# A gated pooling and linear-attention layer: products of two token tiles, and of w_out's two column blocks, interleaved step by step on one stationary matrix

## The edit

Products of the stages in `TWIN` are made in twos. For q, k, gg, pv, pg, mgp, wpo and mgg the two are the two token tiles with the same weight block; for wo they are the two column blocks of w_out with the same token block. The 8 steps of both go alternately, so that two matmuls in a row have the same stationary matrix, and TensorE waits for both banks ahead of the first. q and k are renumbered (head and tile change places) to fit. The list of stages keeps single entries; wo's two now stand next to each other in it. At the start, x's squares 0 to 5 come first, and then the first transposes; the copies of the transposed x move from ScalarE to VectorE; and the loads of `wal` and `w_up` on GpSimd's queue move from ahead of w_ada to behind the loads of v1 and q.

```diff
--- before.py
+++ after.py
@@ -16,6 +16,8 @@
 NP = 4
 NSLOT = 5
 NYO = 5
+
+TWIN = ("q", "k", "gg", "pv", "pg", "mgp", "wpo", "mgg", "wo")
 
 NACC = 7
 EPS = 1e-6
@@ -60,7 +62,7 @@
 def rows_out(p, s):
 
     late = ([("fs", p, s - 1)] if s else []) + ([("fy", p, s - 2)] if s > 1 else [])
-    return [[("wo", p, 2 * s)], [("wo", p, 2 * s + 1)] + late]
+    return [[("wo", p, 2 * s), ("wo", p, 2 * s + 1)], late]
 
 
 def middle(p):
@@ -119,10 +121,11 @@
 
 def all_stages():
     out = []
-    for a in range(2):
-        for s in range(4):
-            out += [("xs", 0, 4 * a + s), ("xm", 0, 4 * a + s)]
-        out += [("xb", 0, 4 * a + i) for i in range(4)]
+    for s in range(8):
+        out += [("xs", 0, s), ("xm", 0, s)]
+        if s == 5:
+            out += [("xb", 0, i) for i in range(4)]
+    out += [("xb", 0, 4 + i) for i in range(4)]
     for j in range(8):
         out += [("ada", 0, j), ("mod", 0, j)] + ([("vc", 0, j - 1)] if j else [])
     out += [("vc", 0, 7)] + [("v", 0, i) for i in range(NACC)]
@@ -368,8 +371,20 @@
                     m = pe.matmul(bk(key), lhsT=slot[:, k, j * 128:(j + 1) * 128], rhs=rhs3[:, k, :], start=(k == 0), stop=(k == 7))
                 m.then_inc(S[key[0] + "_ps"], 1)
 
+            def product2(st, p, i, slot, j, rhs):
+
+                for k in range(8):
+                    for a in range(2):
+                        m = pe.matmul(bk((st, p, i + a)), lhsT=slot[:, k, j * 128:(j + 1) * 128], rhs=rhs[a][:, k, :], start=(k == 0), stop=(k == 7))
+                        if k == 7:
+                            m.then_inc(S[st + "_ps"], 1)
+
             for key in order:
                 st, p, i = key
+                if st in TWIN and i % 2:
+                    continue
+                if st in TWIN:
+                    taken(pe, (st, p, i + 1))
                 if st == "vc":
                     sl = slot_ready(pe, 0, "v0")
                     pe.wait_ge(S["mod"], i + 1)
@@ -424,15 +439,14 @@
                         m = pe.matmul(bk(key), lhsT=hT[s // 4][:, k, (s % 4) * 128:(s % 4 + 1) * 128], rhs=sl[:, k, :], start=(k == 0), stop=(k == 7))
                     m.then_inc(S["v_ps"], 1)
                 elif st in ("q", "k"):
-                    a, h = divmod(i, 4)
-                    product(key, slot_ready(pe, p, st), h, hT[a])
+                    product2(st, p, i, slot_ready(pe, p, st), i // 2, hT)
                 elif st in ("gg", "pv", "pg", "mgp", "mgg"):
-                    j, a = divmod(i, 2)
+                    j = i // 2
                     if st == "pv" and p == 0:
                         pe.wait_ge(S["fold_sb"], 8 * (j // 4) + 8)
-                        product(key, fold[j // 4], j % 4, hT[a])
+                        product2(st, p, i, fold[j // 4], j % 4, hT)
                     else:
-                        product(key, slot_ready(pe, p, f"{st}{j // 4}"), j % 4, hT[a])
+                        product2(st, p, i, slot_ready(pe, p, f"{st}{j // 4}"), j % 4, hT)
                 elif st == "fold":
                     b, k = divmod(i, 8)
                     sl = slot_ready(pe, 0, f"wpt{b}")[:, :, :].rearrange("p k n -> p (k n)").rearrange("p (c d) -> p c d", d=D)
@@ -448,9 +462,9 @@
                         m = pe.matmul(bk(key), lhsT=sc_bc[:, k, :], rhs=sl[:, k, :], start=(k == 0), stop=(k == 7))
                     m.then_inc(S["ga_ps"], 1)
                 elif st == "wpo":
-                    j, a = divmod(i, 2)
+                    j = i // 2
                     pe.wait_ge(S["yp"], 16 * p + 16)
-                    product(key, slot_ready(pe, p, f"wpo{j // 4}"), j % 4, ypool[a])
+                    product2(st, p, i, slot_ready(pe, p, f"wpo{j // 4}"), j % 4, ypool)
                 elif st == "wgo":
                     a, j = divmod(i, 8)
                     pe.wait_ge(S["ot_sb"], 8 * p + 4 * a + 4)
@@ -458,23 +472,25 @@
                 elif st == "wo":
                     s, cb = divmod(i, 2)
                     pe.wait_ge(S["mrg"], 16 * p + 8 * (s // 4) + 8)
-                    sl = slot_ready(pe, p, f"wo{cb}")
+                    sl = [slot_ready(pe, p, f"wo{c}") for c in range(2)]
                     if p == 0:
-                        pe.wait_ge(S["wog"], 8 * cb + 8)
+                        pe.wait_ge(S["wog"], 16)
                     for k in range(8):
-                        m = pe.matmul(bk(key), lhsT=t1[s // 4][:, k, (s % 4) * 128:(s % 4 + 1) * 128], rhs=sl[:, k, :], start=(k == 0), stop=(k == 7))
-                    m.then_inc(S["wo_ps"], 1)
+                        for c in range(2):
+                            m = pe.matmul(bk((st, p, i + c)), lhsT=t1[s // 4][:, k, (s % 4) * 128:(s % 4 + 1) * 128], rhs=sl[c][:, k, :], start=(k == 0), stop=(k == 7))
+                            if k == 7:
+                                m.then_inc(S["wo_ps"], 1)
                 elif st == "kt":
-                    pe.wait_ge(S["k_sb"], 8 * p + 4 * (i // 4) + 4)
+                    pe.wait_ge(S["k_sb"], 8 * p + 8)
                     pT = bk(key).bitcast(BF16)[:, 0:512].rearrange("p (h t) -> p h t", t=128)
                     for h in range(4):
-                        m = pe.transpose(out=pT[:, h, :], in_=kinv[:, 4 * (i // 4) + h, c4], identity=ident[:, :])
+                        m = pe.transpose(out=pT[:, h, :], in_=kinv[:, 2 * h + i // 4, c4], identity=ident[:, :])
                     m.then_inc(S["kt_ps"], 1)
                 elif st == "sc":
-                    pe.wait_ge(S["q_sb"], 8 * p + 4 * (i // 4) + 4)
+                    pe.wait_ge(S["q_sb"], 8 * p + 8)
                     pS = bk(key).rearrange("p (h t) -> p h t", t=128)
                     for h in range(4):
-                        m = pe.matmul(pS[:, h, :], lhsT=kinv[:, 4 * (i // 4) + h, c4], rhs=qd[:, 4 * (i // 4) + h, c4], start=True, stop=True)
+                        m = pe.matmul(pS[:, h, :], lhsT=kinv[:, 2 * h + i // 4, c4], rhs=qd[:, 2 * h + i // 4, c4], start=True, stop=True)
                     m.then_inc(S["sc_ps"], 1)
                 elif st == "o":
                     pe.wait_ge(S["sc_sb"], n)
@@ -485,7 +501,7 @@
                     for h in range(4):
                         hs = slice(h * 256, (h + 1) * 256)
                         pe.matmul(pO[:, hs], lhsT=scs[i % 2][:, h, :], rhs=vtok[:, i, hs], start=True, stop=False)
-                        m = pe.matmul(pO[:, hs], lhsT=qd[:, 4 * (i // 4) + h, c4], rhs=S_bf[:, h, :], start=False, stop=True)
+                        m = pe.matmul(pO[:, hs], lhsT=qd[:, 2 * h + i // 4, c4], rhs=S_bf[:, h, :], start=False, stop=True)
                     m.then_inc(S["o_ps"], 1)
                 elif st == "d":
                     pe.wait_ge(S["kt_sb"], n)
@@ -511,10 +527,6 @@
                 if st == "xs":
                     act.wait_ge(x_in[i], 16 * (p + 1))
                     act.activation(out=xn[i], in_=xt[i % 2] if p else x0[i], func=AF.Square, accum_out=xss[:, i:i + 1]).then_inc(S["x_sq"], 1)
-                elif st == "xb" and p == 0:
-                    a, kp = divmod(i, 4)
-                    act.wait_ge(S["xb_ps"], n)
-                    act.copy(out=hT[a][:, 2 * kp:2 * kp + 2, :], in_=bk(key).bitcast(BF16).rearrange("p (k t) -> p k t", k=2)).then_inc(S["xb_sb"], 1)
                 elif st == "al":
                     act.wait_ge(S["al_ps"], n)
                     if p:
@@ -535,12 +547,13 @@
                         act.wait_ge(S["d_ps"], 8 * p)
                     act.copy(out=vtok[:, i - 8, 512:1024], in_=bk(key)).then_inc(S["v_act"], 1)
                 elif st in ("q", "k"):
-                    a, h = divmod(i, 4)
-                    if i in (0, 4) and st == "q":
-                        act.wait_ge(S["scan"], 8 * p + 4 * a + 4)
+                    h, a = divmod(i, 2)
+                    if i == 0 and st == "q":
+                        act.wait_ge(S["scan"], 8 * p + 8)
                         if p > 1:
                             act.wait_ge(S["g_up"], 8 * p - 7)
-                        act.activation(out=decay[:, p % 2, :, 4 * a:4 * a + 4], in_=gcum[a][:, :, 127::128], func=AF.Exp, scale=-1.0 / 16).then_inc(S["dec"], 1)
+                        for b in range(2):
+                            act.activation(out=decay[:, p % 2, :, 4 * b:4 * b + 4], in_=gcum[b][:, :, 127::128], func=AF.Exp, scale=-1.0 / 16).then_inc(S["dec"], 1)
                     m = 16 * p + (8 if st == "k" else 0) + i
                     if i < 4 and st == "q":
                         act.wait_ge(S["up_ps"], 8 * p + 8)
@@ -647,7 +660,11 @@
                 if st == "xm":
                     dve.wait_ge(S["x_rs"], n)
                     dve.tensor_scalar(out=xn[i], in0=xt[i % 2] if p else x0[i], scalar1=xrs[:, i:i + 1], scalar2=None, op0=ALU.mult).then_inc(S["x_xn"], 1)
-                elif st == "xb" and p:
+                elif st == "xb" and p == 0:
+                    a, kp = divmod(i, 4)
+                    dve.wait_ge(S["xb_ps"], n)
```

(11 more changed lines are left out.)

## The computation

```python
def hybrid_layer(x, c, g_norm, w_ada, b_ada, w_in, w_pool_group, pool_scale,
                 w_alpha_up, b_alpha, g_gla_head, w_pool_out, w_gla_out, w_out):
    mod = jax.nn.silu(c) @ w_ada + b_ada
    shift, scale, gate = jnp.split(mod, 3, axis=-1)
    h = rmsnorm(x, g_norm) * (1.0 + scale[:, None]) + shift[:, None]
    z = h @ w_in
    (pv, pg, q, k, v, gg, a_low, mg_pool, mg_gla) = jnp.split(z, SPLIT_POINTS, axis=-1)

    pooled = causal_multiscale_pool(pv)          # windows 2, 4, 8, 16: mean minus token
    mixed = jnp.einsum('bsgc,gcd->bsgd', pooled, w_pool_group).reshape(B, S, POOL_WIDTH)
    y_pool = mixed * pool_scale * jax.nn.silu(pg)

    log_a = jax.nn.log_sigmoid(a_low @ w_alpha_up + b_alpha) / 16
    o = gla_chunked(q, k, v, log_a)              # 4 heads, dk 128, dv 256
    o = rmsnorm(o, g_gla_head).reshape(B, S, GLA_VAL_DIM)
    y_gla = o * jax.nn.silu(gg)

    merged = (jax.nn.sigmoid(mg_pool) * (y_pool @ w_pool_out)
              + jax.nn.sigmoid(mg_gla) * (y_gla @ w_gla_out))
    return x + gate[:, None] * (merged @ w_out)

# result: rmsnorm(hybrid_layer(...), g_final)
```

## The kernel as it stood

| | |
|---|---|
| time, median of 3 runs | 1271.28 us (1271.06 to 1271.84) |
| profiled execution: its time, and its slowest core's span | 1270.67 us, 1269.1 us |
| TensorE matmul busy | 1223.7 us (96%), 6,576 matmuls |
| TensorE weight loads | 599.2 us (47%), 6,576 |
| VectorE, ScalarE, GpSimd busy | 607.8, 500.4, 353.9 us |
| share of TensorE in the chain that ended last | 91% |
| granted TensorE clock of the cores | 0.992 to 0.999 of full |

### Profiler output for the unedited kernel

The page is one execution under the profiler, slowest core; times in us unless marked ns, Lnnn a source line. Parts: engine busy times, 40 slices in busy tenths (PEclk is TensorE's granted clock), DMA queues, the critical chain, the costliest instruction groups (busy, mean ns, idle before and its releaser), DMA issues.

```text
span 1269.1 us, 22089 instructions; the slowest of 8 cores (1266.0 to 1269.1 us)
## 1 busy us (share of the span) xinstructions
PE 1223.7 (96%) x6576; PEld 599.2 (47%) x6576; DVE 607.8 (48%) x992; ACT 500.4 (39%) x1062; POOL 353.9 (28%) x534
## 2 busy tenths in 40 slices
PE   1899999999999999999999999999999999999997
PEld 1445554454444455454444454545444445555443
DVE  3453565446573146362565226544357324635135
ACT  4162445342154445534035344544215444542402
POOL 6000344214420045221431015421342004521043
PEclk9999999999999999999999999999999999999999
DMA  9996822796379314752178633454237931383103
GB/s 207 169 169 108 185 36 67 152 197 147 78 189 219 84 34 68 147 136 84 34 174 178 179 67 67 76 142 117 67 72 188 217 73 34 68 183 67 67 1 133
DMA packets 29504, 148.47 MB, mean 117 GB/s; under 512 B 4368, under 2 KB 4560, under 8 KB 18384
## 3 DMA queue, kind: packets, MB, share of 16 engines
q0 software_dynamic: 12544, 78.22, 37.3%
q1 hardware_dynamic: 16848, 68.84, 16.1%
HBM read 204.29 MB, written 20.97 MB: 177 GB/s over the span
## 4 chain that ended last, share of the span: by engine, by line
PE 91%; DMA 4%; DVE 1%; POOL 1%; issue 1%; ACT 0%; POOLq 0%; DVEq 0%; ACTq 0%; SPq 0%
PE ps L368 66%; PE ps L465 9%; PE ps L424 8%; DMA yp<-w_ada 3%; PE ps L500 1%; PE ps L487 1%; PE ps L488 1%; PE ps L494 1%; DMA rw<-x 1%; PE ps L393 1%; POOL t L874 1%; PE ps L442 1%; PE ps L417 1%; PE ps L477 1%; PE ps L471 1%
## 5 line engine op out<-in xcount | busy, mean ns | idle before, releaser
L368 PE MATMUL ps<-hT,slot 128*128 128x512 bf16 x2944 | 652.7, 379 | 1.1 <-ACT t L586 0.9
L368 PEld LDWEIGHTS ps<-hT,slot 128*128 128x128 bf16 x2944 | 285.5, 98 | 329.1 <-issue 2.4
L797 POOL DMA_DIRECT2D slot<-w_blocks x70 | 43.1, 616 | 403.8 <-PE ps L368 285.7
L465 PE MATMUL ps<-slot,t 128*128 128x512 bf16 x512 | 119.8, 379 | 3.3 <-POOL t L874 3.3
L368 PE MATMUL ps<-sgg,slot 128*128 128x512 bf16 x512 | 117.7, 379 | 0.0
L368 PE MATMUL ps<-yp,slot 128*128 128x512 bf16 x512 | 113.9, 379 | 0.0
L424 PE MATMUL ps<-slot,hT 128*128 128x512 bf16 x456 | 104.9, 379 | 0.0
L874 POOL TENSOR_TENSOR t<-t,tmp 128x512 bf16<-128x512 bf16 x64 | 76.4, 1195 | 100.7 <-DVE tmp L773 100.7
L617 ACT ACTIVATE junkf<-yo 128x1024 bf16<-128x1024 f32 x27 | 28.4, 1052 | 141.4 <-DVE yo L785 141.4
L685 DVE TENSOR_TENSOR rqk<-ps,rw 128x512 bf16<-128x512 f32 x64 | 44.2, 691 | 82.8 <-PE ps L368 57.7
L752 DVE SCALAR_TENSOR_TENSOR G_f<-G_f,decay,ps 128x256 f32<-128x256 f32 x128 | 53.0, 477 | 61.3 <-PE ps L494 61.2
(11 more groups left out here) (123 smaller groups left out, 1321.7 us busy)
## 6 DMA issues: line engine op xcount, KB each, us to landing
slot<-w_blocks POOLq DMA_DIRECT2D x70, 1024.0 KB, 11.7
rw<-x SPq DMA_DIRECT2D x29, 512.0 KB, 7.9
yo<-x SPq DMA_DIRECT2D x27, 512.0 KB, 6.9
y<-yo SPq DMA_DIRECT2D x27, 512.0 KB, 5.6
slot<-wscr SPq DMA_DIRECT2D x12, 1024.0 KB, 5.2
y<-rw SPq DMA_DIRECT2D x5, 512.0 KB, 2.7
rv<-x SPq DMA_DIRECT2D x4, 512.0 KB, 7.9
rqk<-x SPq DMA_DIRECT2D x4, 512.0 KB, 12.7
```

The source lines that it names most:

```text
L368: m = pe.matmul(bk(key), lhsT=slot[:, k, j * 128:(j + 1) * 128], rhs=rhs3[:, k, :], start=(k == 0), stop=(k == 7))
L465: m = pe.matmul(bk(key), lhsT=t1[s // 4][:, k, (s % 4) * 128:(s % 4 + 1) * 128], rhs=sl[:, k, :], start=(k == 0), stop=(k == 7))
L797: pool.dma_start(out=slots[num[(p, b)] % NSLOT][:, :, :].rearrange("p k n -> p (k n)"), in_=wb_d[WROW[b]]).then_inc(slot_in["cast", num[(p ...
```

## A guess before measuring

Outside its start the kernel was taken as bound by TensorE. 1271 + 58 (bank waits) + 11 (wal) - 3 (stationary matrix) = 1337 us, said as 1332 since some stalls hide each other; 8 in 10 between 1295 and 1355.

## Timing with the edit

Run time went up by 11.8%.

The changed kernel takes 1423.12 us (median of 6 runs) against 1271.56 us: the ratio is 1.1179, with a 95% interval of 1.1154 to 1.1204. One of the six, 1517.81 us, had one die at a lower granted clock; the ratio, and every time of a kernel from here on, leaves such runs out, which makes the changed kernel 1421.75 us. That is 150.2 us more, where 61 us were forecast. Every core is slower: in the profiled execution their spans go from 1408.5 to 1423.0 us, where they went from 1266.0 to 1269.1 us.

What follows compares the result with a forecast made beforehand.

Steps and rivals of the forecast that it cites:

- 3 us for it and 10 us at most: Repeated stationary matrix over 4,096 paired passes: saves at most about 10 us, counted as 3.
- 1258 us for the other side: Evictions in time, wal ahead of q's bulk, 2.6 ns saved per paired pass: about 1258 us; faster by over 0.2%: 0.06.
- behind the scores: Middle stages, k's transposes and scores between two pairs: they fill only 0.44 us of the bank wait, 0.6 us idle.
- for the bank of a product just ended: Middle stages, chunk entries inside a pair (every second chunk): the next bank is the just-ended product's, 1.1 us.
- behind the chunk's squares and state copies: Every second chunk: second eviction stands behind work ending 5 us after the chunk's matmuls begin, 0.9 us more.
- where o's transpose falls inside a pair: Middle stages, every second chunk: o's transpose inside a pair causes a bank wait of about 0.5 us.
- Five waits per two chunks: Middle stages: bank waits of 0.6, 1.1, 0.6, 0.5 and 0.9 us, 3.7 us for two chunks, 16 times: 58 us.
- scores inside a pair: Middle stages, every second chunk: after the 1.1 us wait for a just-ended product's bank, another 0.6 us.
- 5 us off its sum: Whole kernel: some stalls will hide each other, so 1332 us is said instead of the sum of 1337.
- A wait of 11 us was forecast for wal: Start: wal, queued behind v1 and q, comes at 68 us while TensorE wants it at 57.3 us: 11 us.

## Afterwards

### Why the prediction was right in its direction and wrong in its size

**The main cause.** In the middle of each pass four PSUM banks go round, for the products and for the entries of the attention chunks (transposes and scores) that stand between them. Made step by step, the two products of a pair end together. Where a chunk's entry stands next to a pair or inside it, a pair behind it needs banks whose contents have only just been made, or whose eviction is held up, and TensorE stands still until they are emptied. It did so 111 times, 108 us in all by the profile's waits. With only these products single again, and the pairs of q, k and wo and the new start kept, the kernel took 1295.52 us, 126 us less than the changed kernel: 126 of the 150 us are the pairs in the four-bank stages. The middle of the third pass took 164.4 us before, 195.8 after, and 164.4 again. Pairs alone do not need more banks: where three pairs follow each other without an entry between them, their 48 matmuls take 10.38 us, 0.216 us each.

**TensorE gains nothing from two matmuls with one stationary matrix.** The prediction took 3 us for it and 10 us at most. It was nil: the weight loads stayed at 6,576 of 98 ns beside the matmuls, and in one and the same kernel 128 matmuls of pairs took 27.63 us and 64 of single products 13.81 us, 0.216 us each. The Trainium skill, in "TensorE: Matmul & The Clock Gate", section "Back-to-back issue gap", has N/2.4 + 2.5 ns for the gap of a lone matmul at the higher clock, 216 ns for 512 columns, and the trace agrees. The Trainium skill's figure for a sustained stream in the same section, about 131 ns, is not what this kernel shows, and the measurement decides. The Trainium skill's section "Step-by-step: what each phase is for" on that page says that weights can be loaded once for many matmuls; this program still issues one load per matmul, so no run here shows what leaving it out would do. (The prediction's 1258 us for the other side is also a little off by its own terms: 4,096 times 2.6 ns is 10.7 us, which gives 1261.)

**Which waits.** The prediction said that TensorE would wait behind the scores, for the bank of a product just ended, behind the chunk's squares and state copies, and where o's transpose falls inside a pair. All of these are there. Inside a pair they are worst because banks are dealt out in the order of the list, in which the chunk's entries stand between the two products of the pair, while TensorE makes both products first. So the second product gets a bank that was meant for later, and this can be the bank of a product just ended. With the chunks' entries moved out of the pairs the kernel took 1358.35 us, 63 us less than the changed kernel.

**The step that failed: the size of one wait.** Five waits per two chunks were counted, 3.7 us together and 58 us in all (16 times 3.7 is 59). There are seven, 7.5 us together, and the middles of the four passes lose 125 us. In the chain of waits of the third pass, by the distance of the starts less the undisturbed 3.45 us for a pair, 0.44 us for transposes and scores, 0.45 us for o's transpose and 1.32 us for the chunk's own matmuls:

| wait | forecast, us | measured, us |
|---|---|---|
| scores between two pairs | 0.6 | 922.23 - 917.24 - 3.89 = 1.10 |
| bank of a product just ended | 1.1 | 892.33 - 887.34 - 3.45 = 1.54 |
| scores inside a pair | 0.6 | 897.42 - 892.33 - 3.89 = 1.20 |
| eviction behind squares and state copies | 0.9 | 906.95 - 897.42 - 6.90 - 1.32 = 1.31 |
| pair with o's transpose inside, for a product just ended | 0.5 | 911.46 - 906.95 - 3.45 = 1.06 |
| the pair behind that transpose | not counted | 917.24 - 911.46 - 3.90 - 1.28 = 0.60 |
| o's transpose between two pairs | not counted | 0.54 idle + 0.16 = 0.70 |

The 1.28 us taken off in the last row but one is a load of ScalarE's activation table, which stands ahead of the evictions there once in each pass. Four times 7.5 us and this load are 31.3 us, and the middle of the third pass is 31.4 us longer than before.

So the five counted waits cost 40 us more than forecast (6.2 us instead of 3.7, sixteen times), the two that were not counted 21 us, and the table loads, which the prediction put at nothing, 5 us. The common part is this. Each wait was priced as the two evictions alone, 1.1 us less what TensorE does meanwhile. A stop costs more than the wait for the other engine: 0.35 us from the end of the eviction to the first matmul, and 0.16 us because the last matmul ahead of the stop is 379 ns long with nothing 216 ns behind it. That is half a microsecond on each of 112 stops, 57 us. Most of the two uncounted waits is this too.

**Stalls did not hide each other.** The forecast took 5 us off its sum for that. The seven waits as measured, each with the others in place, add up to the whole loss. Why none shortens the next is argued and was not tested: six of the seven are for a bank that was filled just before, so an earlier stop gives them no lead. With the products of a pair one after the other, both banks still asked for ahead, the kernel took 1364.34 us: the middle of the third pass loses 19.2 us instead of 31.4, as the first member is emptied while the second runs. So the common end of the two products costs about two fifths of the loss. What remains comes from asking for both banks at once and from the chunks' places, and these two were not separated.

**The start.** A wait of 11 us was forecast for wal, a small weight block, whose load now stands behind those of v1 and q. The slowest core waited 12.9 us, so that step was right in size there. But another core waited 12.4 us and the other six at most 3.8, and yet all are late: the first matmul on wal is at 65.1 to 73.9 us, where it was at 55.3 to 58.2. What the prediction missed is the input x. The loads of its second token tile landed 20.5 us after issue instead of 12.7, and their transposes began at 36.5 to 41.6 us instead of 31.5 to 33.9. With wal and w_up loaded first again and the rest of the change kept, x's loads took 14.5 us, the first matmul on wal was at 57.1 to 58.7 us, and the kernel took 1407.85 us, 13.9 us less than the changed kernel. So both losses come from the place of the two small loads; how they hold back loads on another queue was not tested. The prediction also missed that the granted clock is low after the long gap: a product that takes 1.73 us took 3.53 us.

**The pairs of w_out.** The prediction had no term for them. With pairs in the eight-bank stages alone the kernel is 24 us slower than before. On a core that took 15.7 us longer, the traces place 7.8 us before wal's first matmul and 7.1 us where TensorE waits for GpSimd's last addition ahead of the w_out products: 4.5 us in the last pass and 0.8 to 0.9 us in each of the other three. A single product of w_out used to run during that wait; as the second of a pair it is made before it.

**What stays open.** Whether TensorE would gain if the second weight load of each pair were left out was not tried. Nor was the order of the list changed so that a single w_out product fills the last wait again.

### What to carry to other kernels

When an engine takes results in twos, count its buffers in twos as well: four banks are two for pairs. That is enough for pairs in a row, but in this kernel every other user of the ring, between two pairs or inside one, made a pair wait for a product just made. Where banks are dealt out in the order of a list, put the entries of a pair next to each other in it. Price each stop of TensorE as the wait plus its restart, about 0.5 us here, before deciding that a small wait may be dropped. A stationary matrix used twice in a row was worth nothing here, where the loads of 98 ns lie beside 512-column matmuls that are 216 ns apart; a kernel with weight loads on its path was not run. A small load that was moved behind large ones on the same queue arrived 55.9 us after its issue instead of 17.2, so look at the others' landing times too when such a load is moved.

The waits themselves can't be left out: without one a product would be written over another that has not been read. The Trainium skill, in "PSUM — Partial Sum Buffer", section "PSUM bank collisions raise a hardware error", has TensorE writing a bank that another engine still reads raise an error and not a stall; no run here shows it.

### What the runs showed of the hardware that was not expected

- The first matmul of a pair starts 0.35 us after the eviction that it waited for has ended, and 16 matmuls that end in a stop take 0.16 us longer than 16 in a stream (3.61 us instead of 3.45). Ahead of a single wo product in the kernel before, the same step was 0.24 us; why a pair has 0.11 us more was not tested.
- After 12.8 us in which TensorE stood still, one product took 3.53 us instead of 1.73, with a mean granted clock of 0.66 from 60 to 80 us on that core; with the gap closed it was 1.00.
- With two small loads (wal of 32 KB and w_up) moved behind large ones on GpSimd's queue, the loads of x's second tile on SyncE's queue landed after 20.5 us instead of 12.7; with the two first again, after 14.5. Why was not tested.
- The same GpSimd addition of 128 x 512 took 1.17 us in one place and 2.01 us in another of the run with pairs in the eight-bank stages alone; the mean went from 1195 to 1297 ns with the change. Its cause was not tested.
